# A gated two-branch decoder layer on eight cores: two merged buffers, three gate slabs by token halves, and later small loads

## The diff under test

Five things are changed.

- The merged tile has two buffers, one for each `r`, with store semaphores of their own; TE and GB (scratch of the combinations) have one buffer each instead of two.
- The quads of gate slabs 13, 14 and 15 run as 13, 14, 15 of the first token half and then the same of the second. The first loads of y for the output projections go with quad 124 instead of 125. The sums of slab 15 have a third place, over the second half of the gate loads, so that the gate loads of r = 1 leave after quad 127.
- In the v groups the fourth mixed tile is made after the normalised tiles instead of before them.
- In quad 0 the sums of the second slab come after t32 and t321.
- At the start the loads of `wsT` and `bs` leave once the first x tiles have landed, and the triangle's mask is made behind all x loads in GpSimd's stream.

```diff
-def q_g(s, tp): return 96 + 2 * s + tp if s < 14 else 124 + 2 * tp + s - 14
+def q_g(s, tp): return 96 + 2 * s + tp if s < 13 else 122 + 3 * tp + s - 13
+W_OWN = w_g(15)
+SUMS_AT[W_OWN] = FIRST_Q[W_OWN] - 1
+def sums_of(w): return 2 if w == W_OWN else w % 2
...
+    SUMS_O = (R2_O, R2_O + 10240, T_O + 26624)
-    TE = [view(R2_O + 24576 + i * 2048, 2048, F32) for i in range(2)]
-    GB = [view(R2_O + 28672 + i * 2048, 2048, F32) for i in range(2)]
+    TE = view(R2_O + 24576, 2048, F32)
+    GB = view(R2_O + 26624, 2048, F32)
-    MGT = view(T_O + 32768, 4096, BF16, "p (c t f) -> p c t f", c=2, t=2)
+    MGT = [view(o, 4096, BF16, "p (c t f) -> p c t f", c=2, t=2) for o in (T_O + 32768, R2_O + 28672)]
...
-                if q in (125, 127):
+                if q in (124, 127):
                     for at in ((0, 1, 2, 3), (4,), (5,), (6,))[k]:
                         load_y(q // 127, 0, q, at)
...
+            elif w == W_OWN:
+                e.wait_ge(s_ys, 16 * 32)
...
             if g > 0:
-                mix_out(g - 1)
+                mix_out(g - 1, (0, 1, 2))
             e.wait_ge(s_rs, g + 1)
...
                                 op0=ALU.subtract, op1=ALU.mult).then_inc(s_dv, 1)
+            if g > 0:
+                mix_out(g - 1, (3,))
...
-                begin(q)
-                c22(q)
+                if q > 0:
+                    begin(q)
+                t32(q)
+                t321(q)
+                if q == 0:
+                    begin(q)
+                d22(q)
...
-        e.wait_ge(s_wsd, 16)
-        e.affine_select(out=S_WSF, ...).then_inc(s_tri, 1)
         load_x(0, 1, 0)
...
         e.dma_start(out=XHALO, in_=xh_d.rearrange("p (k t) -> p k t", k=KC)).then_inc(s_xh, 16)
+        e.wait_ge(s_wsd, 16)
+        e.affine_select(out=S_WSF, ...).then_inc(s_tri, 1)
...
-                    if k < 2 and 2 * u + r > 0:
-                        e.wait_ge(s_ms[t], 16 * (2 * u + r))
-                    e.tensor_tensor(out=MGT[:, c, t, :], ...)
+                    if k < 2 and u > 0:
+                        e.wait_ge(s_ms[r][t], 16 * u)
+                    e.tensor_tensor(out=MGT[r][:, c, t, :], ...)
...
         e.dma_start(out=PP, in_=pp_d).then_inc(s_pp, 16)
+        e.wait_ge(s_x[0], 32)
         e.dma_start(out=S_WSF, ...).then_inc(s_wsd, 16)
...
             if q == 112:
                 e.wait_ge(s_ys, 16 * 32)
-                for r in range(2):
-                    for k in range(4):
-                        load_og(0, r, k, 0)
+                for k in range(4):
+                    load_og(0, 0, k, 0)
+        e.wait_ge(s_q, 7 * 128)
+        for k in range(4):
+            load_og(0, 1, k, 0)
```

More of the change, by code:

```diff
@@ L143, in build_program @@
     RAW = [view(RAW_O + i * 8192, 8192, BF16) for i in range(3)]
-    SUMS = [view(R2_O + i * 10240, 10240, BF16, "p (s k c) -> p s k c", s=5, k=8) for i in range(2)]
-    SUMF = [view(R2_O + i * 10240, 10240, BF16, "p (s f) -> p s f", s=5) for i in range(2)]
+    SUMS_O = (R2_O, R2_O + 10240, T_O + 26624)
+    SUMS = [view(o, 10240, BF16, "p (s k c) -> p s k c", s=5, k=8) for o in SUMS_O]
+    SUMF = [view(o, 10240, BF16, "p (s f) -> p s f", s=5) for o in SUMS_O]
     S2 = [view(R2_O + 20480 + i * 2048, 2048, F32) for i in range(2)]
-    TE = [view(R2_O + 24576 + i * 2048, 2048, F32) for i in range(2)]
-    GB = [view(R2_O + 28672 + i * 2048, 2048, F32) for i in range(2)]
+    TE = view(R2_O + 24576, 2048, F32)
+    GB = view(R2_O + 26624, 2048, F32)
     GV = [view(T_O + i * 1024, 1024, F32) for i in range(12)]
@@ L248, in build_program @@
     s_mg = nc.alloc_semaphore("s_mg")
-    s_ms = [nc.alloc_semaphore("s_ms%d" % t) for t in range(2)]
+    s_ms = [[nc.alloc_semaphore("s_ms%d_%d" % (r, t)) for t in range(2)] for r in range(2)]
     s_wo = [nc.alloc_semaphore("s_wo%d" % i) for i in range(4)]
@@ L345, in quad @@
                 e.wait_ge(s_yb[s][0], ysrc)
-            product(b21(q), SUMS[w % 2][:, 1], XR[s][0])
+            product(b21(q), SUMS[sums_of(w)][:, 1], XR[s][0])
             if q >= 2:
@@ L365, in quad @@
             e.wait_ge(s_ws, 5 * (w - NV) + 2)
-            product(b11(q), SUMS[w % 2][:, 0], XR[s][2])
+            product(b11(q), SUMS[sums_of(w)][:, 0], XR[s][2])
             if q < 2:
@@ L375, in quad @@
             e.wait_ge(s_ws, 5 * (w - NV) + 3)
-            product(b22(q), SUMS[w % 2][:, 3], XR[s][5])
+            product(b22(q), SUMS[sums_of(w)][:, 3], XR[s][5])
             e.wait_ge(s_s2, q + 1)
@@ L384, in quad @@
             e.wait_ge(s_ws, 5 * (w - NV) + 4)
-            product(b12(q), SUMS[w % 2][:, 2], XR[s][1], more=True)
+            product(b12(q), SUMS[sums_of(w)][:, 2], XR[s][1], more=True)
             e.wait_ge(s_st, 6 * q + 2)
@@ L389, in quad @@
             e.wait_ge(s_ws, 5 * (w - NV) + 5)
-            product(b11(q), SUMS[w % 2][:, 4], XR[s][6])
+            product(b11(q), SUMS[sums_of(w)][:, 4], XR[s][6])
         v_group(0)
@@ L559, in wsum @@
                 e.wait_ge(s_v, 128)
+            elif w == W_OWN:
+                e.wait_ge(s_ys, 16 * 32)
             else:
                 e.wait_ge(s_q, 7 * LAST_Q[w - 2] + used)
-            e.tensor_tensor(out=SUMF[w % 2][:, k], in0=plainf(w, ai, aj), in1=plainf(w, bi, bj), op=op).then_inc(s_ws, 1)
+            e.tensor_tensor(out=SUMF[sums_of(w)][:, k], in0=plainf(w, ai, aj), in1=plainf(w, bi, bj), op=op).then_inc(s_ws, 1)
         def begin(q):
@@ L573, in t32 @@
             e.wait_ge(s_q, 7 * q + 2)
-            e.tensor_tensor(out=TE[q % 2], in0=b12(q), in1=S2[q % 2], op=ALU.subtract).then_inc(s_st, 1)
+            e.tensor_tensor(out=TE, in0=b12(q), in1=S2[q % 2], op=ALU.subtract).then_inc(s_st, 1)
         def t321(q):
@@ L578, in t321 @@
             e.wait_ge(s_q, 7 * q + 3)
-            e.tensor_tensor(out=TE[q % 2], in0=TE[q % 2], in1=b11(q), op=ALU.add).then_inc(s_st, 1)
+            e.tensor_tensor(out=TE, in0=TE, in1=b11(q), op=ALU.add).then_inc(s_st, 1)
         def d22(q):
@@ L583, in d22 @@
             e.wait_ge(s_q, 7 * q + 4)
-            e.tensor_tensor(out=b22(q), in0=TE[q % 2], in1=b22(q), op=ALU.add).then_inc(s_st, 1)
+            e.tensor_tensor(out=b22(q), in0=TE, in1=b22(q), op=ALU.add).then_inc(s_st, 1)
         def c22(q):
@@ L592, in g21 @@
             e.wait_ge(s_q, 7 * q + 5)
-            e.tensor_tensor(out=GB[q % 2], in0=TE[q % 2], in1=b21(q), op=ALU.add).then_inc(s_st, 1)
+            e.tensor_tensor(out=GB, in0=TE, in1=b21(q), op=ALU.add).then_inc(s_st, 1)
         def g12(q):
@@ L597, in g12 @@
             e.wait_ge(s_q, 7 * q + 6)
-            e.tensor_tensor(out=GB[q % 2], in0=GB[q % 2], in1=b12(q), op=ALU.subtract).then_inc(s_st, 1)
+            e.tensor_tensor(out=GB, in0=GB, in1=b12(q), op=ALU.subtract).then_inc(s_st, 1)
         def c11(q):
@@ L602, in c11, with mix_out @@
             e.wait_ge(s_q, 7 * q + 7)
-            e.tensor_tensor(out=b11(q), in0=GB[q % 2], in1=b11(q), op=ALU.add).then_inc(s_st, 1)
-        def mix_out(g):
-            for i in range(4):
+            e.tensor_tensor(out=b11(q), in0=GB, in1=b11(q), op=ALU.add).then_inc(s_st, 1)
+        def mix_out(g, tiles):
+            for i in tiles:
                 n = 4 * g + i
@@ L698, in run_dve @@
                 if q == 0:
-                    mix_out(15)
+                    mix_out(15, range(4))
                 q = q_z(h, tp)
@@ L932, in run_pool @@
         load_x(0, 0, 1)
-        e.wait_ge(s_wsd, 16)
-        e.affine_select(out=S_WSF, in_=S_WSF, pattern=[[0, 8], [1, 128]], compare_op=ALU.is_ge, fill=0.0, base=0,
-                        channel_multiplier=-1).then_inc(s_tri, 1)
         load_x(0, 1, 0)
@@ L943, in run_pool @@
         e.dma_start(out=XHALO, in_=xh_d.rearrange("p (k t) -> p k t", k=KC)).then_inc(s_xh, 16)
+        e.wait_ge(s_wsd, 16)
+        e.affine_select(out=S_WSF, in_=S_WSF, pattern=[[0, 8], [1, 128]], compare_op=ALU.is_ge, fill=0.0, base=0,
+                        channel_multiplier=-1).then_inc(s_tri, 1)
         for g in range(16):
@@ L983, in run_pool @@
                     e.wait_ge(s_con, 4 * q + k + 1)
-                    if k < 2 and 2 * u + r > 0:
-                        e.wait_ge(s_ms[t], 16 * (2 * u + r))
-                    e.tensor_tensor(out=MGT[:, c, t, :], in0=OG[0][r][:, 2 * c + t, :], in1=OG[1][r][:, 2 * c + t, :],
+                    if k < 2 and u > 0:
+                        e.wait_ge(s_ms[r][t], 16 * u)
+                    e.tensor_tensor(out=MGT[r][:, c, t, :], in0=OG[0][r][:, 2 * c + t, :], in1=OG[1][r][:, 2 * c + t, :],
                                     op=ALU.add).then_inc(s_mg, 1)
@@ L1037, in store_mg @@
             ee = 2 * pr + r
-            e.dma_start(out=mg_d[tp * 2 + t][:, 2 * ee:2 * ee + 2, :], in_=MGT[:, :, t, :]).then_inc(s_ms[t], 16)
+            e.dma_start(out=mg_d[tp * 2 + t][:, 2 * ee:2 * ee + 2, :], in_=MGT[r][:, :, t, :]).then_inc(s_ms[r][t], 16)
         def load_xy(c):
@@ L1070, in run_sp @@
                     load_xy(0)
```

(11 more changed lines are left out.)

## The computation

```python
p = einsum('bsd,dc->bsc', x, w_in)              # 2048 -> 9 * 2048 columns
ua, va, za, xb, cb, bb, zb, ga, gb = split(p)
ya = chunked_sgu(ua, va, ...) * silu(za)        # u * (W_s LN(gelu(v)) + b_s), chunks of 128
yb = short_gated_conv(xb, cb, bb, ...) * silu(zb)
merged = (sigmoid(ga + b) * einsum('bse,ed->bsd', ya, w_oa)
          + sigmoid(gb + b) * einsum('bse,ed->bsd', yb, w_ob))
x = layer_norm(DN_ALPHA * x + einsum('bsd,de->bse', merged, w_out), ln_g, ln_b)
```

## The kernel as it stood

| what | value |
|---|---|
| time, median of 3 runs | 2568.26 us (2563.82 to 2940.23) |
| profiled execution, its time and the span of its slowest core | 2564.56 us, 2563.0 us |
| spans of the eight cores | 2543.3 to 2563.0 us |
| TensorE busy in the span | 2458.3 us, 96% |
| DVE, ScalarE, GpSimd busy | 1680.8, 506.4, 350.8 us |

### Its profile

One profiled execution on the slowest core, in us unless ns is written; L12 is line 12 of the kernel. 1 busy time (PEld: TensorE's weight loads), 2 busy tenths in 40 slices (PEclk: granted clock), 3 DMA queues, 4 the chain that ended last, 5 costly groups with the idle time before them and its releaser, 6 DMA issues.

```text
span 2563.0 us, 38175 instructions; the slowest of 8 cores (2543.3 to 2563.0 us)
## 1 busy us (share of the span) xinstructions
PE 2458.3 (96%) x12580; PEld 1221.6 (48%) x12580; DVE 1680.8 (66%) x2749; ACT 506.4 (20%) x797; POOL 350.8 (14%) x313
## 2 busy tenths in 40 slices
PE   5999899999999999999999999999998986999998
PEld 4788644444444444444444444444443433444443
DVE  2577766766676876767768764444457865884755
ACT  1111133333322121121121222222210000000211
POOL 2111022122100000000000000000002212321432
PEclk9999899999999999999999999999999998999999
DMA  9844544644536454546352244554496696669542
GB/s 146 136 103 101 112 128 116 143 120 111 133 74 124 84 111 98 99 95 128 69 109 58 54 99 128 139 156 133 132 315 227 209 292 227 208 191 317 214 187 93
DMA packets 117262, 366.41 MB, mean 143 GB/s; under 512 B 8528, under 2 KB 61904, under 8 KB 87248
## 3 DMA queue, kind: packets, MB, share of 16 engines
q0 software_dynamic: 34256, 151.01, 29.9%
q1 hardware_dynamic: 78496, 183.07, 21.7%
q10 hardware_dynamic: 4320, 29.89, 3.5%
HBM read 368.13 MB, written 130.02 MB: 194 GB/s over the span
## 4 chain that ended last, share of the span: by engine, by line
PE 79%; DMA 12%; DVE 6%; issue 2%; POOL 1%; DVEq 0%; SPq 0%; ACT 0%; POOLq 0%; ACTq 0%
PE ps L284 69%; PE ps L415 7%; DMA mx_s<-arena 3%; DMA mg_s<-arena 3%; DVE arena L660 2%; DMA arena<-y_s 2%; DMA arena<-xT 2%; DVE arena L671 1%; DMA arena<-wo_s 1%; PE ps L322 1%; DMA arena<-wf_s 1%; DVE arena L562 1%; DVE arena L547 1%; POOL arena L986 1%; DVE arena L612 1%
## 5 line engine op out<-in xcount | busy, mean ns | idle before, releaser
L284 PE MATMUL ps<-arena 128*128 128x512 bf16 x8960 | 1950.3, 380 | 47.9 <-DVE arena L574 39.4
L284 PEld LDWEIGHTS ps<-arena 128*128 128x128 bf16 x8960 | 875.7, 98 | 1113.7 <-issue 72.4
L562 DVE TENSOR_TENSOR arena<-arena 128x1024 bf16<-128x1024 bf16 x480 | 342.9, 757 | 44.4 <-DMA arena<-wo_s 42.6
L301 PE MATMUL ps<-arena 128*128 128x256 bf16 x2048 | 237.4, 280 | 35.1 <-DMA arena<-xT 34.5
L301 PEld LDWEIGHTS ps<-arena 128*128 128x128 bf16 x2048 | 204.7, 100 | 64.9 <-issue 37.1
L415 PE MATMUL ps<-arena 128*128 128x512 bf16 x1024 | 223.0, 381 | 3.7 <-DMA arena<-wf_s 3.7
L425 ACT ACTIVATE arena<-ps 128x512 f32<-128x512 f32 x160 | 95.6, 597 | 629.2 <-PE ps L284 629.1
L912 POOL DMA_DIRECT2D arena<-w_q x64 | 34.8, 544 | 1168.5 <-PE ps L284 1140.7
L574 DVE TENSOR_TENSOR arena<-ps,arena 128x512 f32<-128x512 f32 x160 | 109.5, 684 | 124.0 <-PE ps L284 124.0
L579 DVE TENSOR_TENSOR arena<-arena,ps 128x512 f32<-128x512 f32 x160 | 110.0, 687 | 97.0 <-PE ps L284 85.9
L584 DVE TENSOR_TENSOR ps<-arena,ps 128x512 f32<-128x512 f32 x160 | 111.3, 696 | 83.1 <-PE ps L284 71.6
(11 more groups left out here) (65 smaller groups left out, 1057.6 us busy)
## 6 DMA issues: line engine op xcount, KB each, us to landing
arena<-w_q POOLq DMA_DIRECT2D x64, 1024.0 KB, 9.6
g_s<-arena SPq DMA_DIRECT2D x32, 1024.0 KB, 9.2
arena<-g_s SPq DMA_DIRECT2D x128, 256.0 KB, 5.2
arena<-wo_s POOLq DMA_DIRECT2D x32, 1024.0 KB, 9.0
y_s<-arena SPq DMA_DIRECT2D x32, 896.0 KB, 7.2
arena<-y_s ACTq DMA_DIRECT2D x28, 1024.0 KB, 19.7
mx_s<-arena SPq DMA_DIRECT2D x64, 256.0 KB, 4.3
arena<-mx_s SPq DMA_DIRECT2D x16, 1024.0 KB, 6.2
```

The source lines that it names most:

```text
L284: m = e.matmul(out, lhs[:, k, :], rhs[:, k, :], start=(k == 0 and not more), stop=(k == 7), skip_group_check=more)
L301: m = e.matmul(ps[:, n % 4, 0:256], xk[:, k // 2, c * 128:(c + 1) * 128], wv[:, k, :], start=(k == 0), stop=(k == KC - 1))
L562: e.tensor_tensor(out=SUMF[w % 2][:, k], in0=plainf(w, ai, aj), in1=plainf(w, bi, bj), op=op).then_inc(s_ws, 1)
```

## Expected

TensorE was taken to bound the kernel, busy 2458 of 2563 us. Gains of 28 + 4 + 3 + 8 + 6 + 1 = 50, less 4 for new waits, gave 2564 - 46 = 2518 us, range 2502 to 2543.

## Measured

Faster: a run takes 0.99% less time than it did.

| what | before | changed |
|---|---|---|
| times of undisturbed runs | 2568.26, 2563.82, 2565.27 us | 2540.11, 2540.70 us |
| ratio, with its 95% interval | 1 | 0.9901 (0.9872 to 0.993) |
| slowest core's span, profiled | 2563.0 us | 2538.6 us |
| mean of the eight spans | 2553.8 us | 2532.0 us |
| TensorE busy, slowest core | 2458.3 us | 2444.6 us |

The change makes the kernel 25 us, or 1.0%, faster; 46 us were forecast.

What follows compares the result with a forecast made beforehand.

Steps and rivals of the forecast that it cites:

- its largest term: Last projections: two merged buffers give stores four quads to land, so nearly all of TensorE's 28.7 us t32 wait goes; counted 28.
- a smaller one: Quad 0: t32 wait of 10.7 us shortened and half-speed matmuls behind it sped up; minus 6 us in all.
- 4 of clock: Last projections: about 4 us of clock gained along with the removed t32 waits.
- 3 at the output weights: Wait of 3.7 us for the last quarter of the output weights, whose load stands behind GpSimd's adds: minus 3.
- 7 us of y waits: Wait of 7.6 us on y: first loads start with quad 124 instead of 125, gaining a quad of 12 us; minus 7.
- 1 of clock: Output projection: 1 us of clock gained along with the removed y waits.
- a risk, priced at 4 with the rest: New waits, 4 us: r = 1 gate loads leave after quad 127 among y loads; slab loads still wait for adds.
- The start: Kernel start: small loads go later, minus 1 us; the triangle may now come late.
- my step that small loads later don't lessen the bytes ahead of the last x tile: Kernel start: the bytes ahead of the last x tile stay the same, so only minus 1 us.
- The way to the slower side: Late gate loads and quad 128's slab behind y, DVE stalls, clock drops, DMA traffic sets slab landing: 2575 us; slower 0.03.
- terms that come to 40: Middle of the kernel: terms of the last projections, 28 and 4 of clock, and of y, 8.

## Afterwards

### Why the prediction was right in its direction and wrong in its parts

The forecast was 46 us less (2518 us, which is 1.8% and not the 1.9% written) and the kernel got 25 us faster (2540 us). The sum was too large because its largest term was; a smaller one was too small, and the two errors partly cancel.

**The main cause.** What the change gains is about 15 us in the front, by DVE's order in the v groups and at quad 0, and 11 to 15 us in the middle, by the two merged buffers; the new order of the gate slabs gives 3 to 10 us of it back (about 2 more come at the end). Here the front is the time up to the first halo row product of quad 32 (L322 before, L331 after), the middle that from there to the last matmul of the last quad, and the tail the rest, all as means over the cores. Two kernels on one chip show the two gains: with DVE's order alone put into the kernel before, the front took 671.0 us and the middle 1626.8; with the merged buffers alone, 685.4 and 1611.6: 14 us in the front and 15 in the middle. By the mean span of all their undisturbed dies they lie 16.5 and 13.6 us under the kernel before on that chip. What the middle doesn't gain is held by the reload of y: with an eighth of y's bytes the middle took 1583.1 us, 36 to 39 less than in the changed kernel, and the kernel 2495.8.

**Two merged buffers: the step that failed.** I said that with them "nearly all of the 28.7" us that TensorE waits for t32 in the last projections would go, with 4 of clock, and 3 at the output weights. They gave 15.2 us in the middle and 2.7 in the tail by the profiles, 13.6 in all by the spans on one chip: half of the 28 + 4 + 3 = 35 or less. I had followed the longest stall, 17.9 us on the slowest core (up to 28 on others), back to a slab that GpSimd loaded late, and from there to a merged store it waited for, and read that as a lack of buffers. But the store had taken 33.65 us to land, and the one question I did not ask was why. It ran among the reload of 14 MB of y, with the DMA engines 95% busy from 2090 to 2130 us. Taking away the wait for the store let the same burst stall the gate loads instead: one of 256 KB took 43 us to land where the merged buffers were alone and 37 in the changed kernel, and the stall was 16 to 20 us and 16 to 24. What did go are the short stalls (11 us on the slowest core, 5 in the mean) and part of the long one (18 us in the mean of the cores, against 26 in the kernel with DVE's order alone on the same chip). For the 4 us of clock no row had been named; waits and clock together are what the 15.2 us measure. The Trainium skill's page "HBM Reference", section "Specifications (TRN2)", puts a core's share at about 358 GB/s with both cores of a domain streaming. The bursts here, on eight cores at once, moved 309 to 334 GB/s over 40 us, so the trace agrees with a share near that over such stretches; one core moved 374 GB/s for 19 us with the merged buffers alone, which is above it.

**y's first loads one quad earlier.** I took 7 us of y waits and 1 of clock off, and the y waits did vanish. But the gate loads of r = 1, which the same edit moved behind quad 127, fell into the burst, and TensorE waited 9 to 14 us, at quad 130, for a t32 held up behind them. I had named this as a risk, priced at 4 with the rest. With the old order put back the middle took 1612.9 us, against 1619.3 and 1622.4 with the new one, each on another chip. Here an earlier start of one load in a full stretch only chose which load is late. That held again when the gate loads got rows of 8 KB instead of 2 KB: this stall fell to 4 us or less, and waits of 3 to 8 us for y came back. The Trainium skill's page "DMA: Bandwidth & Descriptors", section "Queues, rings and completion order", says that each DMA engine takes turns between the queues it has work for, a packet at a time. That fits with a queue of larger rows getting more; the runs here don't show the turns themselves.

**Quad 0 and the v groups: a right mechanism at half its size, and one left out.** For t32 of quad 0 I gave 6 us, and none for the v groups. The front gave 15. Of these, 6.3 were there when quad 0 began (290.4 to 284.1 us, mean of the cores): the mixer's matmuls no longer wait for normalised tiles, 5.5 us on the slowest core and 7.9 in the mean, since DVE makes these before it waits for a store of a mixed tile. I had seen the row of those 5.5 us and left it out. The other 8.7 came between there and the first b quad: the wait of 6 to 13 us for t32 fell away whole, and with it the slow matmuls behind it (16 in 6.47 us before, 24 in 5.3 us with DVE's order alone). Two things did this, by core 7's rows. DVE reached the last v group's mixed tiles 0.9 us after TensorE began quad 0 and not 5.9, as the v groups no longer lag. And from there to t32 it needed 5.8 us and not 12.6: the five sums went behind t32, as I had said, and the store that the fourth mixed tile waits for, which I had left in the way, now lands while the eight normalised tiles are made, so DVE waited 0.40 us for it, where it had waited 4.3.

**The start: no gain shown.** I gave 1 us. The first x tiles came 4 us earlier (19.6 instead of 24.0 us on core 7), and a later one was waited for that much longer (8.0 instead of 4.2); x's waits are 36.4 us in all there against 34.5. In the mean of the cores they are 30 to 36 us in the five profiles of kernels with this edit and 30.4 to 32 in the three without, so 1 us cannot be told from the spread. This fits my step that small loads later don't lessen the bytes ahead of the last x tile.

**The way to the slower side** that I named, late gate loads and DMA traffic in place of GpSimd's waits, is what ate the gain, though it did not outweigh it. That the time still fell inside my range of 2502 to 2543 us owes something to luck: the middle gave 4 us for terms that come to 40 before the 4 set against them, and the front gave 15 for 7. It lies near the range's slow end.

### What to carry to other kernels

When a chain of waits ends in a DMA that took far longer than its usual time (here 34 us for 256 KB, where the median is 8.5), look at the DMA share of the stretch before giving a second buffer the whole stall: here the cause was the traffic around the store, and the single buffer was only a part of it. In the stretches with full DMA engines, reordering only named another victim here; fewer bytes in them helped (an eighth of y's bytes gave 36 to 39 us in the middle). Moving bytes out of such a stretch was not tried. And an engine that waits for a store in the middle of its stream delays everything behind it, so work that others wait for goes ahead of that wait; with small edits this gave as much here as the second buffer.

### What the runs showed of the hardware

- With 7 y loads of 1 MB under way, a gate tile of 256 KB took 21.3 us at the median, and one on the chain 37; with an eighth of the y bytes 7.3 at the median.
- TensorE's granted clock was 1.00 up to the 13 us stall, 0.62 within it and 0.86 over the 14 us behind it; it was 0.57 within the 24 us stall and 0.90 over the 15 us behind it, so between its levels of 1.2 and 2.4 GHz. In quad 0 of the kernel before, behind a stall of 10.6 us, 16 matmuls took 6.47 us at a clock of 0.55; with a stall of 2.1 us there, 24 took 5.34 us at 1.00.
- Almost without waits the middle took 1583.0 to 1584.3 us on all eight cores. The spread of the middle in the other kernels (1617.6 to 1625.4 us in the changed one) is made by waits, not by TensorE.
